# Hybrid decoder step on one core: the convolution state's transposes move from behind the first to behind the fourth tile of the output projection, the layer norm sums three tiles later

**Trace summary.** How to read it: one execution, slowest core, us unless ns; L and a number is a source line. 1 busy time by engine, 2 the same in 40 slices (tenths; PEclk the granted TensorE clock), 3 DMA queues, 4 the chain that set the end, 5 groups by cost and what they waited for, 6 DMA issues and landing times.

```text
span 1420.6 us, 21062 instructions
## 1 busy us (share of the span) xinstructions
PE 1306.9 (92%) x8007; PEld 770.3 (54%) x8007; DVE 376.6 (27%) x991; ACT 160.2 (11%) x303; POOL 149.9 (11%) x228
## 2 busy tenths in 40 slices
PE   3999999979999999999999988999998999999996
PEld 3777787757776555444444444444444444444443
DVE  3123799995025411111111111111111111111110
ACT  3011233003115000000000000000000000000000
POOL 0000009960000000000000000000000000000000
PEclk9999999989999999999999999999999999999999
DMA  9843232173324799999999999999999999999993
GB/s 320 299 147 128 92 136 102 61 256 122 119 119 186 304 413 406 415 421 419 413 417 419 420 419 410 420 403 409 419 412 418 407 414 403 410 410 420 408 416 119
DMA packets 85789, 456.42 MB, mean 321 GB/s; under 512 B 14791, under 2 KB 17185, under 8 KB 37230
## 3 DMA queue, kind: packets, MB, share of 16 engines
q1 hardware_dynamic: 72704, 436.23, 75.2%
q10 hardware_dynamic: 8590, 15.03, 3.2%
q0 software_dynamic: 4464, 4.74, 1.8%
HBM read 448.30 MB, written 22.08 MB: 331 GB/s over the span
## 4 chain that ended last, share of the span: by engine, by line
PE 55%; DMA 22%; DVE 14%; SPq 5%; issue 1%; DVEq 1%; ACT 0%; POOL 0%; ACTq 0%; POOLq 0%
DMA wbuf<-in_w 20%; PE bank L934 18%; PE bank L958 12%; PE bank L910 9%; DVE reg L1117 8%; PE bank L678 8%; PE bank L803 7%; SPq L319 5%; DVE reg L1011 2%; DMA wbuf<-in_w_in 2%; PE bank L643 1%; DVEq L1331 1%; DMA x_sb<-in_x_sample 1%; DVE reg L1397 1%; PE bank L889 0%
## 5 line engine op out<-in xcount | busy, mean ns | idle before, releaser
L934 PE MATMUL bank<-wbuf,reg 128*64 128x256 f32 x3968 | 441.2, 380 | 21.5 <-DMA wbuf<-in_w 20.5
L934 PEld LDWEIGHTS bank<-wbuf,reg 128*64 128x64 f32 x3968 | 289.1, 137 | 181.1 <-DMA wbuf<-in_w 36.9
L958 PE MATMUL bank<-wbuf,reg 128*64 128x512 f32 x992 | 232.8, 623 | 37.3 <-DVE reg L1397 36.7
L678 PE MATMUL bank<-reg,wbuf 128*128 128x288 f32 x896 | 223.5, 409 | 4.5 <-DMA wbuf<-in_w_in 4.5
L678 PEld LDWEIGHTS bank<-reg,wbuf 128*128 128x128 f32 x896 | 170.0, 191 | 50.6 <-issue 4.9
L910 PE MATMUL bank<-reg 128*64 128x512 f32 x744 | 178.8, 603 | 0.0
L958 PEld LDWEIGHTS bank<-wbuf,reg 128*64 128x64 f32 x992 | 73.1, 143 | 177.0 <-issue 174.3
L803 PE MATMUL bank<-reg,wbuf 128*128 128x288 f32 x512 | 125.3, 406 | 0.0
L1011 DVE TENSOR_TENSOR reg<-reg,bank 128x256 f32<-128x256 f32 x31 | 13.1, 421 | 418.9 <-PE bank L934 418.9
L1117 DVE SCALAR_TENSOR_TENSOR reg<-reg,small 128x256 f32<-128x256 f32 x348 | 122.6, 428 | 0.0
L383 POOL DMA_INDIRECT out<-reg,idx_now x31 | 48.6, 1569 | 644.1 <-issue 644.1
(11 more groups left out here) (208 smaller groups left out, 453.6 us busy)
## 6 DMA issues: line engine op xcount, KB each, us to landing
wbuf<-in_w SPq DMA_DIRECT2D x372, 1024.0 KB, 23.2
wbuf<-in_w_in SPq DMA_DIRECT2D x28, 1024.0 KB, 12.4
wbuf<-in_w_out SPq DMA_DIRECT2D x16, 1024.0 KB, 10.2
x_sb<-in_x_prompt ACTq DMA_DIRECT2D x4, 1024.0 KB, 6.1
out<-x_sb ACTq DMA_DIRECT2D x2, 1024.0 KB, 6.3
reg<-in_cache_k ACTq DMA_DIRECT2D x1, 1024.0 KB, 12.7
x_sb<-in_cache_v ACTq DMA_DIRECT2D x1, 1024.0 KB, 20.5
out<-in_cache_k ACTq DMA_DIRECT2D x1, 992.0 KB
```

The costliest lines, as they stand in the source:

```text
L678: ins = pe.matmul(bk(out, T), w[:, k, P * m:P * m + P], rhs[:, k, :], start=(k == 0), stop=(k == KT - 1))
L934: ins = pe.matmul(bank[b][BLK * half_:BLK * half_ + BLK, 0:256], xw[:, 2 * (k % 8) + k // 8, :], w[:, k, 256 * half_:256 * half_ + 256], s ...
L958: ins = pe.matmul(bank[2 + part_][BLK * half_:BLK * half_ + BLK, :], hT[:, c % 2, c // 2, :], w[:, c, 1024 * half_ + 512 * part_:1024 * ha ...
```

**Timings so far.**

| | before |
|---|---|
| time, median of 3 runs | 1421.96 us (1421.89 to 1425.27) |
| span of the profiled execution | 1420.6 us |
| TensorE busy | 1306.9 us (92%) |
| VectorE busy | 376.6 us (27%) |
| ScalarE busy | 160.2 us (11%) |
| GpSimd busy | 149.9 us (11%) |

**Reference program.**

```python
def hybrid_layer(x, ...):
    n = rms_norm(x, norm1_g)
    a, gt, q, k, v = jnp.split(n @ w_in, [...], axis=-1)
    u = a * jax.nn.sigmoid(gt)
    u_ext = jnp.concatenate([conv_past, u], axis=1)
    c = causal_depthwise_conv(u_ext, conv_w, conv_b)           # width 31
    c = jax.nn.silu(layer_norm(c, conv_norm_g, conv_norm_b))   # over the 1024 channels
    new_conv = u_ext[:, -(CONV_WIDTH - 1):]                    # the last 30 rows are an output
    ...
    x = x + jnp.concatenate([c, o], axis=-1) @ w_out           # o: attention output
    h2 = rms_norm(x, norm2_g).reshape(B * T, D_MODEL)
    y = x + hier_moe(h2, ...)                                  # top 2 of 8 experts in the top group of 4
    return y, new_conv, new_k, new_v
```

**Change tried.** The transposes of the last input rows stand behind tile 3 instead of tile 0 of the first half, the sum for the mean behind tile 9 instead of 6, the sum for the variance behind tile 12 instead of 9. On ScalarE the copies of tiles 7 to 9 come before the squares instead of behind them, those of tiles 10 and 11 before the square root instead of between and behind the Silus, and a square root of one element ahead of the wait for the variance makes the table load for it happen there.

```diff
@@ ScalarE
-            for m in (5, 6):
+            for m in range(5, 10):
                 heads_half(m)
 
             act.wait_ge(ln_n, 1)
             act.activation(lsq.rearrange("p j t -> p (j t)"), mixT[:, 0:CJ, :].rearrange("p j t -> p (j t)"), ACT.Square
                            ).then_inc(ln_sq, 1)
-            for m in (7, 8, 9):
+            for m in (10, 11):
                 heads_half(m)
+            act.activation(misc[0:1, 63:64], misc[0:1, 62:63], ACT.Sqrt)
             act.wait_ge(ln_ps, 2)
             act.activation(lrstd, bk(7, T), ACT.Sqrt, bias=eps, scale=1.0 / DC).then_inc(ln_rt, 1)
             for j in range(CJ):
                 act.wait_ge(ln_n, 2 + j // 4)
                 act.activation(mixT[:, j, :], mixT[:, j, :], ACT.Silu, bias=lnb[:, j:j + 1], scale=lng[:, j:j + 1]
                                ).then_inc(mix_ready, 1)
-                if j == 3:
-                    heads_half(10)
-            heads_half(11)
@@ TensorE
                 if m >= 4:
                     pe.wait_ge(yh_sb, m - 3)
                 half_product(1 + m // 8, 48, m, m % 4, CJ, True).then_inc(yh_ps, 1)
-                if m == 0:
+                if m == 3:
                     pe.wait_ge(u_ready, 4 + CJ)
                     for j in range(CJ):
                         turn(bank[4 + j // 4][0:PAST, P * (j % 4):P * (j % 4) + P], up[:, j, TP:TP + PAST])
                         ins = turn(bank[6 + j // 4][0:TS, P * (j % 4):P * (j % 4) + P], us[:, j, NB * PAST:])
                     ins.then_inc(utok_ps, 1)
-                if m == 6:
+                if m == 9:
                     pe.wait_ge(utok_sb, 4)
                     pe.wait_ge(ln_red, 1)
                     pe.matmul(bk(6, T), ones, lsum, start=True, stop=True).then_inc(ln_ps, 1)
-                if m == 9:
+                if m == 12:
                     pe.wait_ge(ln_red, 2)
                     pe.matmul(bk(7, T), ones, lsum, start=True, stop=True).then_inc(ln_ps, 1)
```

**Effect.** New time over old: 0.995, so faster.

| | before | after |
|---|---|---|
| time, median of 6 runs | 1422.83 us (1421.89 to 1425.91) | 1418.2 us (1415.1 to 1419.23) |
| span of the profiled execution | 1420.6 us | 1417.4 us |
| TensorE busy | 1306.9 us | 1306.2 us |
| ScalarE busy | 160.2 us | 160.2 us |

The kernel became faster, by little but beyond the spread of the runs: the ratio is 0.995, interval 0.9938 to 0.9961, which is 5.5 to 8.8 us. The median is 1.7 us above the forecast range. The times of both kernels lie in two clusters some 3 us apart (1421.89 to 1423.23 and 1425.27 to 1425.91 before, 1415.1 to 1415.52 and 1418.09 to 1419.23 after), so the difference of the medians, 4.6 us, depends on how the runs fall; lowest against lowest it is 6.8 us.

The account below looks back on a forecast made before the run. The prediction took TensorE's 9.78 us wait for VectorE as the bound; tile 4 starting 8.4 us earlier plus 0.27 us at the first sum made 8.7 us, giving 1413.3 us, range 1411.3 to 1416.5.

Parts of the forecast that it names:

- The wait for VectorE is filled, the transposes wait for nothing: Half projection: tiles 1 to 3 fill TensorE's 9.78 us wait, running from 288.8 to about 300.5 us, past VectorE's release.
- The first sum comes late enough not to wait: First layer norm sum: loses its 0.27 us wait, as tile 9 ends at about 328.6 us, VectorE's reduction at 325.5.
- A new wait of tile 4 for ScalarE: Half projection: tile 4 needs bank 0, which ScalarE empties first at 304.66 us in 0.41 us, so starts at about 305.2.
- tiles 4 to 9 at the same 3.9 us as before: Half projection after the new wait: tiles keep about 3.9 us each, from 96 instructions for six tiles in 23.45 us.
- The forecast 8.7 us: Total gain in the half projection: tile 4 starts 8.4 us earlier, plus 0.27 us from the first sum.
- The layer norm keeps up: End of half projection: last Silu 8.7 us after the second sum starts, at 349.5 us; tile 15 at about 353.
- Everything behind moves along: After the half projection: weight loads hang on tile counts and move along, and so should the expert steps.
- The rival that the memory eats over 4.5 us: Expert steps: shifted loads meet memory in another phase, losing over 4.5 us; 1418.5 us, no change; within 0.3% had 0.06.

**Why the prediction was right in direction and too large in size.**

The main cause of the measured gain is that TensorE no longer stands 9.8 us in front of the transposes, and that the later sums don't make it stand for VectorE instead. With the transposes alone put back behind the first tile, a wait of 11.02 us returned and the kernel took 1424.9 us beside 1424.7 for the kernel before. With the transposes alone moved, it took 1425.09 us: the wait was then paid in front of the first layer norm sum (6.71 us) and of tile 4 (3.10 us). Only the move of the transposes together with the later sums and ScalarE's new order gave the ratio of 0.995 (0.9938 to 0.9961).

Point by point:

- **The wait for VectorE is filled, the transposes wait for nothing.** Right. Tiles 1 to 3 and the transposes follow without a gap, and the transposes take 1.91 us instead of 3.49, at a granted clock of 1.00 instead of 0.51.
- **The first sum comes late enough not to wait.** Right: VectorE's reduction ended at 326.41 us (322.24 + 4.17), TensorE came to the sum at about 332.
- **A new wait of tile 4 for ScalarE, which empties bank 0 only behind seven DMA issues.** Right in kind, and it took 3.92 and 3.29 us in two profiles of the changed kernel. The forecast start of 305.2 us became 306.95 and 305.87. The first gate of this chain is still VectorE: behind its last gate product it clears the router's weight tile (a memset), ScalarE's DMA issues wait for that, and the copy stands behind them. The memset began at 300.62 and 299.71 us in the two profiles of the changed kernel and at 298.90 us in one with the same instructions up to there (the sums put back), so up to 1.7 us here come without any change of the program. In the two kernels with the old sums and ScalarE's old order it began at 298.84 and 298.03 us; whether the change adds to the delay is not shown.
- **The step that failed: tiles 4 to 9 at the same 3.9 us as before.** The forecast used the old 23.45 us for six tiles and counted the new wait as idle time alone. The clock fell behind the wait, to 0.56 over 3.9 us, close to the 1.2 GHz level of the two (1.2 and 2.4 GHz), and the six tiles took 25.21 us, 1.8 us more. With the wait filled with constant products they took 23.55 us at a clock of 1.00 and the kernel took 1415.4 us against 1417.61 beside it. The trace before had the warning: its transposes, behind 9.78 us of idle time, took 3.29 us at 0.51. The prediction read that as something the change gives back and not as something its own new wait would cause. The forecast 8.7 us less 1.8 is 6.9; from the start of tile 0 to the end of tile 15 the two profiles are 6.2 and 6.8 us shorter than the one before. The page "TensorE: Matmul & The Clock Gate" of the Trainium skill, Part 1, says that "the default state is throttled, and activity releases the throttle"; the pair of runs with the wait idle and filled agrees, 0.60 against 1.00 from 306 to 310 us.
- **The layer norm keeps up.** Right: the last Silu ended 3.3 us ahead of tile 15 (352.97 and 356.25 us), and 8.85 us after the second sum started; 8.7 was forecast. ScalarE's table load for the square root, 1.28 us, fell at 340.87 us, outside the chain. The page "ScalarE: Activation LUTs" of the Trainium skill, section "What ACT_TABLE_LOAD costs", gives about 1283 ns for the load of any set, and the trace has that.
- **Everything behind moves along.** Nearly. From the first expert product to the end it took 957.8 us before and 958.4 and 959.8 after, so 0.6 to 2.0 us were lost there. Over all eight profiles, the four that reached the experts before 460 us took 958.4 to 959.8 us, the four that reached them after 462 us took 957.4 to 958.2. So an earlier start goes with a loss of about 1 us, and its cause was not tried. The rival that the memory eats over 4.5 us falls.
- **The range.** It was too narrow above. Between the half projection and the experts the first 32 transposes of x took 3.88 us in four profiles and 5.44 to 5.48 in four others, with the same 0.6 and 2.0 us of idle time before them. In the kernel before, with 3.88 us, the granted clock was 1.00 there; in the changed kernel, with 5.47, it was 0.53 in the first 2 us. Both profiles of the changed kernel had the long case, the one of the kernel before the short one. So the profiles of the two kernels differ by 3.2 us only: 6.2 us won in the first half of the output projection, less 0.8 by which its first tile started later (285.60 against 284.79 us), 1.6 at the transposes of x and 0.6 in the expert steps.

How large the rest was is shown by the kernel in which ScalarE copies the first four banks before its DMA issues: no wait of tile 4, no slow clock, 1411.68 us and a ratio of 0.9916 (0.99 to 0.9933), 5.9 us below the changed kernel beside it.

What stays open: why the transposes of x meet the low clock in some executions. It happened at starts of 425.4, 426.5, 432.5 and 433.0 us and not at 420.8, 423.8, 431.9 and 442.1, so no order by time is seen. Four profiles each way don't show whether it goes with a program or with an execution, nor that it makes the two clusters of times; that was not tried. The 19 times of the kernel before in the last set spread from 1421.04 to 1426.43 us with no gap as wide, so the clusters themselves are not certain.

**What to carry to other kernels.**

Moving work into a wait only helps if the next thing in the queue is also late enough: follow the order of the engine to its next waits, and move them together, on the engine that feeds them too (the transposes moved alone gave 1425.09 us, the whole change with only the sums put back 1431.83). When a forecast contains a new idle stretch of 3 to 4 us on TensorE, don't take the old row for the tiles behind it but add what the low clock costs them, here 1.8 us on top of the wait. Let an engine empty the banks that are soon reused before it turns to DMA issues: seven of them held ScalarE for 4.9 us (299.78 to 304.66 us), and putting four copies ahead of them took another 5.9 us off.

**What was not expected of the hardware.**

- The clock was low behind an idle stretch as short as 2.71 us (0.57 over 4 us; tiles 4 to 6 took 13.57 us for 48 instructions, against 11.8 for 48 at full clock), and behind those of 3.10, 3.29 and 3.92 us too (0.56 to 0.62), in every profile that had one.
- Behind a short idle stretch the clock falls once the work is back: it was 1.00 while TensorE stood from 303.0 to 306.9 us and 0.56 from 306.9 to 310.8. In the long stretch of the kernel before (288.8 to 298.6 us) it fell already within it, to 0.64 on average, and was 0.51 during the transposes behind it.
- The same short transposes behind the same idle time took 3.88 us in four profiles and about 5.46 in four others. The Trainium skill's page "TensorE: Matmul & The Clock Gate", Part 1, calls the count of slow matmuls at a kernel's start "run-variable". The one kernel profiled twice here took 5.47 and 5.46 us, so no pair of profiles shows the same kernel both ways.
